# Mixer phase of a hybrid decoder layer: weight slabs loaded one call earlier, adaLN blocks split in halves and spread over the steps

## The chip, the cores and the metric

One Trainium2 chip, 8 NeuronCores. Every core runs the same program on its own 1024 of the 4 x 2048 tokens; nothing is exchanged between cores. The metric is the device time in microseconds of the slowest core.

## The reference, cut to what matters

The layer is a mixer of two branches, merged by sigmoid gates, and a squared-ReLU MLP, each behind adaLN modulation. The model width is 2048, the MLP width 8192.

```python
mod = (silu(c) @ w_ada + b_ada)[:, None, :]
sh1, sc1, g1, sh2, sc2, g2 = jnp.split(mod, 6, axis=-1)
h = layernorm(x) * (1 + sc1) + sh1
proj = h @ w_in                 # u_ssm 1024, u_pool 1024, g_a 2048, g_b 2048
z = gelu(s5(u_ssm))
y_a = (z @ w_val) * sigmoid(z @ w_gate)
y_b = pool(u_pool) @ w_pool_out
merged = sigmoid(g_a) * y_a + sigmoid(g_b) * y_b
x = layernorm(alpha * x + g1 * (merged @ w_out), ln1_g, ln1_b)
h = layernorm(x) * (1 + sc2) + sh2
x = layernorm(alpha * x + g2 * (square(relu(h @ w_ff1)) @ w_ff2), ln2_g, ln2_b)
```

`mod` depends on the sequence alone: six vectors of 2048, for which all of w_ada (2048 x 12288, float32) has to be read.

## The kernel before, in words

The program is written as five instruction lists, one per engine; a helper adds each instruction with the semaphore waits that its inputs need, and each engine goes through its list in order. Matrices lie in HBM as float32. They are loaded by POOL's queue, which casts to bfloat16 on the way, as slabs of 128 partitions x 16 row blocks x 512 columns (2 MB in SBUF). The class WStream holds two such buffers and hands them out in turn; a load waits on POOL until the matmuls that last read its buffer are done (L122 is the line in the helper from which every transfer is issued). The bias row b_ada is loaded by SP.

The stages, one after another, most with a barrier between them: parameters and first adaLN vectors; layer norm and projection of the S5 branch; S5 scan; pooling branch; the mixer phase, which the change is about; the w_out projection with the residual; second layer norm; MLP; last layer norm.

The mixer phase is the loop over mb (four blocks of 512 output channels). A block has four steps, each with one slab: step 0 the GLU's value and gate (two half slabs of w_glu_val and w_glu_gate, 128 matmuls), step 1 the gate g_a (w_in, 128 matmuls), step 2 the pool output (w_pool_out, half a slab, 64 matmuls), step 3 the gate g_b (w_in, 128 matmuls). All matmuls are 128 x 128 weights against 512 columns into one of eight PSUM banks, written by the helper mm_group (L1051), and ScalarE and VectorE empty the banks. Behind step 3 the block computes three blocks of adaLN outputs for later stages with ada_block: 512 columns of g1 (to slot[0], a part of the tile BIG), of the second shift and of the second scale (through ada_vec_a to modA). An ada_block takes a slab of w_ada through the same two buffers, 16 matmuls with the replicated vector crep as weights (L419), and one addition of the bias on VectorE (L423); ada_vec_a adds a multiplication with the identity (L433) and a reduction (L436) that turn a row into a column. A barrier follows the four blocks; behind it the w_out slabs and the residual x are loaded.

The order of work on POOL is the order of the calls of load in the program: the four slabs of the block, three w_ada slabs, the next block.

```python
def load(self, parts):
    i = self.nxt
    self.nxt = (self.nxt + 1) % len(self.bufs)
    ...
        ops.append(self.k.dma("pool", dst_fn(buf), src, deps=[self.rel_op[i]]))
```

Of the kernel before, what the change touches and what calls it, by code (L numbers as in the profile page):

```python
# [7 lines left out]
BF16 = mybir.dt.bfloat16  # L8
I32 = mybir.dt.int32
ALU = mybir.AluOpType  # L10
AF = mybir.ActivationFunctionType
AX = mybir.AxisListType

D = 2048
# [202 lines left out]
def wsrc(w, r0, nrows, c0, ncols):  # L217
    return w[r0:r0 + nrows, c0:c0 + ncols].rearrange("(kc p) n -> p kc n", p=128)


def build(debug=None):
# [9 lines left out]
    w_ada = din("w_ada", [D, 6 * D])  # L231
    b_ada = din("b_ada", [1, 6 * D])
    w_in = din("w_in", [D, 6144])
# [8 lines left out]
    w_val = din("w_glu_val", [1024, D])  # L242
    w_gate = din("w_glu_gate", [1024, D])
    w_pool = din("w_pool", [1024, 256])
    pool_scale = din("pool_scale", [1024])
    w_pool_out = din("w_pool_out", [1024, D])
# [18 lines left out]
    with es:  # L265
        k = K(nc, es)
        banks = Banks(k)
        ws = WStream(k, 2)

        HT = k.sb([128, 16, 1024], BF16, name="HT")  # L270
        BIG = k.sb([128, 45056], BF16, name="BIG")
        RB = k.sb([128, 17408], BF16, name="RB")
        identf = k.sb([128, 128], F32, name="identf")
# [22 lines left out]
        def carve(reg, off, n, dt):  # L296
            v = reg[:, off // 2:(off + n) // 2]
            return v.bitcast(dt) if dt != BF16 else v
# [749 lines left out]
        def mm_group(bk, fr_, n_k, lhs_fn, rhs_fn, deps):  # L1048
# [3 lines left out]
                            [fr_] + list(deps) if kc == 0 else (), signal=(kc == n_k - 1))  # L1052
            return last

        for mb in range(4):
            c0 = mb * 512
            buf, dops, bi = ws.load([(lambda b_: b_[:, 0:8, :], wsrc(w_val, 0, 1024, c0, 512)), (lambda b_: b_[:, 8:16, :], wsrc(w_gate, 0, 1024, c0, 512))])
            last = None
            stepA = {}
            for m in range(4):  # L1060
# [11 lines left out]
                    s1_free[si] = o2  # L1072
                    stepA[(m, half)] = o2
            ws.release(bi, last)
            buf, dops, bi = ws.load([(lambda b_: b_[:], wsrc(w_in, 0, D, 2048 + c0, 512))])
            for m in range(4):
                for half in range(2):
                    hs = slice(half * 512, (half + 1) * 512)
# [6 lines left out]
                    s1_free[si] = o2  # L1085
                    stepA[(m, half)] = o2
            ws.release(bi, last)
            buf, dops, bi = ws.load([(lambda b_: b_[:, 0:8, :], wsrc(w_pool_out, 0, 1024, c0, 512))])
            stepB = {}
            for m in range(4):  # L1090
                for half in range(2):
# [4 lines left out]
                    banks.rel(bg, o1)  # L1096
                    stepB[(m, half)] = o1
            ws.release(bi, last)
            buf, dops, bi = ws.load([(lambda b_: b_[:], wsrc(w_in, 0, D, 4096 + c0, 512))])
            fin = []  # L1100
            for m in range(4):
                for half in range(2):
# [9 lines left out]
                    fin.append(o3)  # L1112
            ws.release(bi, last)
            AB_free[0] = fin
            g1_ops.append(ada_block(2 * D + mb * 512, dst=slot[0][:, mb * 512:(mb + 1) * 512]))
            o_sh2 += ada_vec_a(3, lambda blk: modA[:, 2, 4 * blk:4 * blk + 4], blks=(mb,))
            o_sc2 += ada_vec_a(4, lambda blk: modA[:, 3, 4 * blk:4 * blk + 4], blks=(mb,))
        k.barrier()

        if debug == "merged":  # L1120
# [181 lines left out]
```

How the kernel before makes its waits and increments, by code:

```python
        def run(engine, ws=ws, fn=fn, sem=sem):  # L93
            for (s, v) in ws:
                engine.wait_ge(s, v)
            ins = fn(engine)
            if sem is not None:
                ins.then_inc(sem, 1)
# [20 lines left out]
        def run(engine, ws=ws, s=s, out=out, in_=in_, kw=kw):  # L119
            for (ss, v) in ws:
                engine.wait_ge(ss, v)
            engine.dma_start(out=out, in_=in_, **kw).then_inc(s, 16)
# [7 lines left out]
        def run(engine, ws=ws):  # L130
            for (s, v) in ws:
                engine.wait_ge(s, v)
```

## Time and profile before

| What | Value |
|---|---|
| two runs | 3006.02 and 3298.01 us, median 3152.01 |
| the profiled execution | 3011.7 us, span of its slowest core (core 6) 3010.2 us |
| TensorE matmuls busy | 1852.3 us, 62% of the span |
| VectorE, ScalarE, GpSimd busy | 36%, 13%, 4% |
| loaded by POOL's queue | 164.11 MB written, packets' time 38.1% of 16 engines' span |
| HBM read | 367.28 MB on this core |

The profiled execution is read on its slowest core. Its own time is the span and 1.5 us around it. Times in the rows are microseconds from the span's start; a matmul group's busy time is the sum over pipelined instructions, and some matmul records are missing.

### The profile page before, as it was taken

The page shows a single profiled execution, that of the slowest core. Times are in us where ns is not written, and L with a number is a line of the kernel's source. Part 1 is how long each engine was busy: PE and PEld are TensorE (multiplying, and loading weights), DVE is VectorE, ACT ScalarE, POOL GpSimd, SP SyncE. Part 2 cuts the span into 40 slices and gives each one's busy share as a digit, 9 for nine tenths or more (in the row PEclk, how much of TensorE's full clock was granted, in tenths as well). Part 3 has the DMA queues.
Part 4 walks back from the last instruction along what each step waited for, and adds up shares of the span by engine and source line. Part 5 has one row for each costly group of instructions (what it writes and reads, how often), then busy time and mean ns, then how long its engine had stood idle before and what let it go on. Part 6 is the DMA issues. An engine that isn't in the chain of part 4 may idle for free.

```text
span 3010.2 us, 24898 instructions; the slowest of 8 cores (2976.8 to 3010.2 us)
## 1 busy us (share of the span) xinstructions
PE 1852.3 (62%) x8837; PEld 863.6 (29%) x9000; DVE 1079.6 (36%) x1787; ACT 380.1 (13%) x661; POOL 130.0 (4%) x97
## 2 busy tenths in 40 slices
PE   2302353154211456778686839559999999999950
PEld 1101121022111222323232314224444444444420
DVE  2587344544555151212121203534431321321343
ACT  0011121021111111101010100231001001001001
POOL 0000000000000000000000000000000000000013
PEclk8655676577555677979898959779999999999975
DMA  8900610010000414575757583666456456556512
GB/s 127 138 4 1 126 43 0 28 70 14 0 0 0 63 29 74 80 112 80 113 79 114 87 199 56 112 98 82 64 79 84 68 73 84 74 69 82 84 56 84
DMA packets 172713, 213.18 MB, mean 71 GB/s; under 512 B 3000, under 2 KB 164272, under 8 KB 167856
## 3 DMA queue, kind: packets, MB, share of 16 engines
q0 software_dynamic: 162128, 164.11, 38.1%
q1 hardware_dynamic: 10464, 47.47, 5.3%
q8 instruction: 75, 1.23, 0.2%
q14 instruction: 46, 0.38, 0.0%
HBM read 367.28 MB, written 8.39 MB: 125 GB/s over the span
## 4 chain that ended last, share of the span: by engine, by line
PE 55%; DVE 19%; DMA 15%; issue 5%; ACT 4%; POOL 1%; DVEq 1%; SPq 0%; ACTq 0%; POOLq 0%
PE bank L1051 44%; DMA s_wb<-w_ada 6%; PE bank L714 5%; DMA s_wb<-w_in 4%; DMA s_wb<-w_glu_gate 3%; DVE s_BIG L829 2%; PE bank L419 2%; DVE s_stat L663 2%; PE bank L961 2%; DMA s_wb<-w_out 1%; POOL s_BIG L1238 1%; DVE s_HT L688 1%; DVE s_BIG L1239 1%; DVE s_BIG L615 1%; ACT s_BIG L787 1%
## 5 line engine op out<-in xcount | busy, mean ns | idle before, releaser
L1051 PE MATMUL bank<-s_HT,s_wb 128*128 128x512 bf16 x3008 | 664.1, 380 | 28.9 <-DMA s_wb<-w_ff 17.3
L1051 PE MATMUL bank<-s_wb,s_RB 128*128 128x512 bf16 x2508 | 553.2, 380 | 49.8 <-DMA s_wb<-w_out 41.4
L1051 PEld LDWEIGHTS bank<-s_HT,s_wb 128*128 128x128 bf16 x3072 | 300.9, 98 | 391.0 <-issue 31.1
L1051 PEld LDWEIGHTS bank<-s_wb,s_RB 128*128 128x128 bf16 x2560 | 250.8, 98 | 352.2 <-issue 53.0
L419 PE MATMUL bank<-s_wb,s_crep 128*128 128x512 bf16 x374 | 127.7, 511 | 188.4 <-DMA s_wb<-w_ada 184.4
L714 PE MATMUL bank<-s_wb,s_HT 128*128 128x512 bf16 x496 | 141.9, 450 | 120.7 <-DVE s_HT L688 91.7
L1051 PE MATMUL bank<-s_BIG,s_wb 128*128 128x512 bf16 x756 | 176.7, 395 | 33.4 <-DMA s_wb<-w_glu_gate 32.8
L1202 DVE TENSOR_TENSOR s_RB<-s_RB 128x512 bf16<-128x512 bf16 x128 | 54.2, 425 | 379.8 <-ACT s_RB L1200 379.8
L1222 DVE TENSOR_TENSOR s_BIG<-bank,s_BIG 128x512 f32<-128x512 f32 x128 | 88.5, 692 | 250.1 <-PE bank L1051 250.0
L1200 ACT ACTIVATE s_RB<-bank 128x512 bf16<-128x512 f32 x128 | 76.4, 597 | 724.2 <-PE bank L1051 705.9
L419 PEld LDWEIGHTS bank<-s_wb,s_crep 128*128 128x128 bf16 x384 | 46.7, 125 | 267.0 <-issue 250.5
L1051 PEld LDWEIGHTS bank<-s_BIG,s_wb 128*128 128x128 bf16 x768 | 77.4, 101 | 132.5 <-issue 48.8
L714 PEld LDWEIGHTS bank<-s_wb,s_HT 128*128 128x128 bf16 x512 | 56.3, 112 | 201.5 <-issue 163.2
L1224 DVE TENSOR_TENSOR s_BIG<-s_BIG 128x512 f32<-128x512 f32 x128 | 88.7, 693 | 13.3
L903 PE MATMUL bank<-s_BIG 64*128 64x128 bf16 x64 | 14.6, 300 | 123.1 <-DVE s_BIG L851 123.1
L663 DVE BATCH_NORM_STATS2 s_stat<-s_BIG 128x6 f32<-128x512 f32 x128 | 78.9, 679 | 16.7 <-DMA s_BIG<-x_prev 10.7
L423 DVE TENSOR_TENSOR s_ADA<-bank,s_ADA 128x512 f32<-128x512 f32 x16 | 11.1, 692 | 202.5 <-PE bank L419 198.4
L122 POOL DMA_DIRECT2D s_wb<-w_ff x32 | 36.6, 1143 | 848.7 <-PE bank L1051 818.3
L678 PE MATMUL bank<-s_identb,s_BIG 128*128 128x128 bf16 x256 | 18.5, 230 | 87.2 <-DVE s_BIG L737 87.2
L961 PE MATMUL bank<-s_HT,s_wb 128*128 128x512 bf16 x248 | 58.2, 390 | 21.8 <-DMA s_wb<-w_in 21.4
L1070 DVE TENSOR_TENSOR s_BIG<-bank,s_BIG 128x512 f32<-128x512 f32 x32 | 22.1, 692 | 134.4 <-ACT s_BIG L1068 134.4
L1109 DVE TENSOR_TENSOR s_BIG<-s_BIG 128x512 f32<-128x512 f32 x32 | 22.2, 692 | 130.0 <-ACT s_BIG L1107 130.0
(198 smaller groups left out, 1390.5 us busy)
## 6 DMA issues: line engine op xcount, KB each, us to landing
s_wb<-w_ff POOLq DMA_DIRECT2D x32, 2048.0 KB, 17.5
s_wb<-w_ada POOLq DMA_DIRECT2D x24, 2048.0 KB, 24.4
s_wb<-w_in POOLq DMA_DIRECT2D x12, 2048.0 KB, 16.1
s_BIG<-x_own SPq DMA_DIRECT2D x16, 1024.0 KB, 6.1
s_BIG<-x_prev SPq DMA_DIRECT2D x8, 1024.0 KB, 5.8
s_wb<-w_out POOLq DMA_DIRECT2D x4, 2048.0 KB, 27.0
out<-s_BIG SPq DMA_DIRECT2D x8, 1024.0 KB, 3.9
s_ADA<-b_ada SPq DMA_DIRECT2D x24, 256.0 KB, 7.5
```

The lines of the kernel that those rows point to most:

```text
L122: engine.dma_start(out=out, in_=in_, **kw).then_inc(s, 16)
L419: last = k.op("pe", lambda e, kc=kc, bk=bk, buf=buf: e.matmul(banks.f32(bk), lhsT=crep[:, kc, :], rhs=buf[:, kc, :], start=(kc == 0), stop ...
L615: tfree = k.op("dve", lambda e, g=g, gi=gi: e.scalar_tensor_tensor(out=Tsb[:, g, :], in0=identf[:], scalar=dvec[:, g:g + 1], in1=Ttmp[:, g ...
L663: o = k.op("dve", lambda e, q=q: e.bn_stats(out=stat[:, q, :], in_=src_fn(q)), deps if q == 0 else ())
L714: last = k.op("pe", lambda e, kc=kc, bk=bk, n2=n2: e.matmul(banks.f32(bk), lhsT=hT_fn(kc), rhs=wu[n2][:, kc, :], start=(kc == 0), stop=(kc ...
L829: dvc(lambda e, gi=gi, gq=gq, nm_w=nm_w, nm_v=nm_v: e.tensor_tensor_scan(out=tm[nm_w][:, gi, 1:129], data0=m8[:, gq:gq + 1].broadcast_to([ ...
L961: last = k.op("pe", lambda e, kc=kc, m=m, half=half, bk=bk, buf=buf: e.matmul(banks.f32(bk), lhsT=buf[:, kc, m * 128:(m + 1) * 128], rhs=H ...
L1051: last = k.op("pe", lambda e, kc=kc: e.matmul(banks.f32(bk), lhsT=lhs_fn(kc), rhs=rhs_fn(kc), start=(kc == 0), stop=(kc == n_k - 1)), [fr_ ...
L1200: o1 = k.op("act", lambda e, bk=bk, ri=ri: e.activation(out=rl[ri], in_=banks.f32(bk), func=AF.Relu), [last, rl_free[ri]])
L1202: o2 = k.op("dve", lambda e, ri=ri, f=f, hs=hs: e.tensor_tensor(out=aT[:, f, hs], in0=rl[ri], in1=rl[ri], op=ALU.mult), [o1, a_free[0]])
L1222: o1 = k.op("dve", lambda e, bk=bk, ti=ti, ns=ns: e.tensor_tensor(out=tf[ti], in0=banks.f32(bk), in1=slot[0][:, ns], op=ALU.mult), [last, ...
L1224: o2 = k.op("dve", lambda e, ti=ti, j=j, ns=ns: e.tensor_tensor(out=xres[:, j, ns], in0=xres[:, j, ns], in1=tf[ti], op=ALU.add), [o1, r2_o ...
```

## The change

The slabs of the 16 steps are listed ahead of the loop, and p5_load, called at each step, issues the load of the step's slab and of the next one where they aren't issued yet. The twelve ada_blocks behind the steps become 24 half blocks of 256 columns (ada_half). They have one weight buffer of their own, adaW (8 KB per partition, in BIG at 76 KB), and use half of the bias tile. They are placed behind the matmuls of each step: two behind step 0 (g1), two behind step 1 (second shift), one behind step 2 and one behind step 3 (second scale).

```diff
+        def p5_load(idx):
+            for i_ in (idx, idx + 1):
+                if i_ < 16 and i_ not in p5_loaded:
+                    p5_loaded[i_] = ws.load(p5_specs[i_])
+            return p5_loaded[idx]
+
+        adaW = carve(BIG, 76 * KB, 8 * KB, BF16).rearrange("p (a b) -> p a b", a=16)
+        adaW_free = [None]
+
+        def ada_half(n0, dst):
+            d_w = k.dma("pool", adaW, wsrc(w_ada, 0, D, n0, 256), deps=[adaW_free[0]])
+            d_b = k.dma("sp", bada[:, 0:256], b_ada[:, n0:n0 + 256].broadcast_to([128, 256]), deps=[state["bada_free"]])
+            bk, fr = banks.get()
+            last = None
+            for kc in range(16):
+                last = k.op("pe", lambda e, kc=kc, bk=bk: e.matmul(banks.f32(bk)[:, 0:256], lhsT=crep[:, kc, :], rhs=adaW[:, kc, :], start=(kc == 0), stop=(kc == 15)),
+                            [fr, o_crep, d_w] if kc == 0 else (), signal=(kc == 15))
+            adaW_free[0] = last
+            o = k.op("dve", lambda e, bk=bk, dst=dst: e.tensor_tensor(out=dst, in0=banks.f32(bk)[:, 0:256], in1=bada[:, 0:256], op=ALU.add), [last, d_b, state["modbc_free"]])
+            banks.rel(bk, o)
+            state["bada_free"] = o
+            return o
...
+        def ada_p5(mb, step):
+            if step == 0:
+                for hb in (2 * mb, 2 * mb + 1):
+                    g1_ops.append(ada_half(2 * D + hb * 256, slot[0][:, hb * 256:(hb + 1) * 256]))
+            elif step == 1:
+                for hb in (2 * mb, 2 * mb + 1):
+                    o_sh2.append(ada_half_a(3, 2, hb))
+            elif step == 2:
+                o_sc2.append(ada_half_a(4, 3, 2 * mb))
+            else:
+                o_sc2.append(ada_half_a(4, 3, 2 * mb + 1))
+
         for mb in range(4):
             c0 = mb * 512
-            buf, dops, bi = ws.load([(lambda b_: b_[:, 0:8, :], wsrc(w_val, 0, 1024, c0, 512)), (lambda b_: b_[:, 8:16, :], wsrc(w_gate, 0, 1024, c0, 512))])
+            buf, dops, bi = p5_load(4 * mb + 0)
...
             ws.release(bi, last)
-            buf, dops, bi = ws.load([(lambda b_: b_[:], wsrc(w_in, 0, D, 2048 + c0, 512))])
+            ada_p5(mb, 0)
+            buf, dops, bi = p5_load(4 * mb + 1)
...
             AB_free[0] = fin
-            g1_ops.append(ada_block(2 * D + mb * 512, dst=slot[0][:, mb * 512:(mb + 1) * 512]))
-            o_sh2 += ada_vec_a(3, lambda blk: modA[:, 2, 4 * blk:4 * blk + 4], blks=(mb,))
-            o_sc2 += ada_vec_a(4, lambda blk: modA[:, 3, 4 * blk:4 * blk + 4], blks=(mb,))
+            ada_p5(mb, 3)
```

ada_half_a is ada_half into half of modbc with the same multiplication and reduction behind it. Steps 2 and 3 are edited as step 1.

## Rows read from the trace of the kernel before

**Rows 1.** The page: chain that ended last, by line; one group with its idle time.

```profile
PE bank L1051 44%; DMA s_wb<-w_ada 6%; PE bank L714 5%; DMA s_wb<-w_in 4%; DMA s_wb<-w_glu_gate 3%; DVE s_BIG L829 2%; PE bank L419 2%; DVE s_stat L663 2%; PE bank L961 2%; DMA s_wb<-w_out 1%; POOL s_BIG L1238 1%; DVE s_HT L688 1%; DVE s_BIG L1239 1%; DVE s_BIG L615 1%; ACT s_BIG L787 1%
...
L419 PE MATMUL bank<-s_wb,s_crep 128*128 128x512 bf16 x374 | 127.7, 511 | 188.4 <-DMA s_wb<-w_ada 184.4
```

**Rows 2.** Waits of TensorE, 1159.7 to 1757: us in total, times, longest.

```profile
PE bank L419 <- DMA s_wb<-w_ada: 112.6, 8, 19.8
PE bank L1051 <- DMA s_wb<-w_glu_gate: 32.8, 4, 20.5
PE bank L1051 <- DMA s_wb<-w_in: 8.3, 4, 3.7
```

**Rows 3.** Timeline of TensorE, mixer phase: start, busy us, count, [idle before].

```profile
1159.71 30.64 PE L1051 MATMUL bank<-s_BIG,s_wb 128*128 128x512 bf16 x126 [20.47 <-DMA s_wb<-w_glu_gate]
...
1343.92 27.79 PE L1051 MATMUL bank<-s_HT,s_wb 128*128 128x512 bf16 x125
1371.55 13.98 PE L1051 MATMUL bank<-s_BIG,s_wb 128*128 128x512 bf16 x63
...
1415.26 3.62 PE L419 MATMUL bank<-s_wb,s_crep 128*128 128x512 bf16 x16
1438.71 5.22 PE L419 MATMUL bank<-s_wb,s_crep 128*128 128x512 bf16 x16 [19.83 <-DMA s_wb<-w_ada]
1454.02 3.57 PE L419 MATMUL bank<-s_wb,s_crep 128*128 128x512 bf16 x8 [10.09 <-DMA s_wb<-w_ada]
...
1464.19 30.29 PE L1051 MATMUL bank<-s_BIG,s_wb 128*128 128x512 bf16 x126 [4.09 <-DMA s_wb<-w_glu_gate]
...
1746.98 6.37 PE L419 MATMUL bank<-s_wb,s_crep 128*128 128x512 bf16 x16 [7.40 <-DMA s_wb<-w_ada]
```

**Rows 4.** Stretches of 2 us: last three columns granted clock, DMA share, GB/s.

```profile
1420.00:1422.00 2.00, 0.00 (x0) 0.00 (x0) 0.00 (x0) 0.00 (x0) 0.64 (x1) 0.88 1.18 170
...
1428.00:1430.00 2.00, 0.00 (x0) 0.00 (x0) 0.00 (x0) 0.00 (x0) 0.00 (x0) 0.50 1.04 155
...
1442.00:1444.00 2.00, 1.92 (x9) 0.69 (x7) 0.00 (x0) 0.00 (x0) 0.00 (x0) 1.00 1.12 161
```

**Rows 5.** Timeline of POOL: the issues of three w_ada slabs.

```profile
1232.33 1.14 POOL L122 DMA_DIRECT2D s_wb<-w_ada  x1 [12.66 <-PE bank L1051]
...
1416.23 1.15 POOL L122 DMA_DIRECT2D s_wb<-w_ada  x1 [28.95 <-PE bank L1051]
1419.49 1.14 POOL L122 DMA_DIRECT2D s_wb<-w_ada  x1 [2.12 <-PE bank L419]
```

**Rows 6.** DMA issues, 1141 to 1757: count, KB each, median us to landing.

```profile
s_wb<-w_ada POOLq DMA_DIRECT2D x12, 2048.0 KB, 21.7
s_wb<-w_in POOLq DMA_DIRECT2D x8, 2048.0 KB, 15.1
...
s_wb<-w_pool_out POOLq DMA_DIRECT2D x4, 1024.0 KB, 8.2
```

**Rows 7.** DMA issues, whole span: the slab with 256 columns.

```profile
s_wb<-w_pool POOLq DMA_DIRECT2D x1, 512.0 KB, 5.8
```

**Rows 8.** The chain that ended last, end of the phase: start, us, what.

```profile
1753.60 0.70 DVE s_ADA L423
...
1757.81 36.47 DMA s_wb<-w_out
```

**Rows 9.** Timeline of TensorE, pooling branch: groups of 16 matmuls with 16 columns.

```profile
1029.93 0.55 PE L970 MATMUL bank<-s_tail,s_wb 128*128 128x16 bf16 x16
1030.34 7.07 PE L961 MATMUL bank<-s_HT,s_wb 128*128 128x512 bf16 x31
```

**Rows 10.** Span and mean granted clock of two cores.

```profile
core 1: 2978.1 us, clock 0.804
...
core 6: 3010.2 us, clock 0.798
```

More of the change, by code:

```diff
@@ L1053, in mm_group @@
             return last
+        p5_specs = []
+        for mb_ in range(4):
+            c0_ = mb_ * 512
+            p5_specs.append([(lambda b_: b_[:, 0:8, :], wsrc(w_val, 0, 1024, c0_, 512)), (lambda b_: b_[:, 8:16, :], wsrc(w_gate, 0, 1024, c0_, 512))])
+            p5_specs.append([(lambda b_: b_[:], wsrc(w_in, 0, D, 2048 + c0_, 512))])
+            p5_specs.append([(lambda b_: b_[:, 0:8, :], wsrc(w_pool_out, 0, 1024, c0_, 512))])
+            p5_specs.append([(lambda b_: b_[:], wsrc(w_in, 0, D, 4096 + c0_, 512))])
@@ new lines, in build @@
+        p5_loaded = {}
+        def p5_load(idx):
[18 more added lines that the diff above has]
+            return o
@@ new lines, in ada_half_a @@
+        def ada_half_a(vi, mrow, hb):
+            o = ada_half(vi * D + hb * 256, modbc[:, 0:256])
+            o2 = k.op("dve", lambda e: e.tensor_tensor(out=dtmp[:, 0:256].rearrange("p (a b) -> p a b", a=2), in0=modbc[:, 0:256].rearrange("p (a b) -> p a b", a=2),
+                                                      in1=identf[:].unsqueeze(1).broadcast_to([128, 2, 128]), op=ALU.mult), [o])
+            o3 = k.op("dve", lambda e: e.tensor_reduce(out=modA[:, mrow, 2 * hb:2 * hb + 2], in_=dtmp[:, 0:256].rearrange("p (a b) -> p a b", a=2), axis=AX.X, op=ALU.add), [o2])
+            state["modbc_free"] = o3
+            return o3
@@ L1087, in build @@
             ws.release(bi, last)
-            buf, dops, bi = ws.load([(lambda b_: b_[:, 0:8, :], wsrc(w_pool_out, 0, 1024, c0, 512))])
+            ada_p5(mb, 1)
+            buf, dops, bi = p5_load(4 * mb + 2)
             stepB = {}
@@ L1098, in build @@
             ws.release(bi, last)
-            buf, dops, bi = ws.load([(lambda b_: b_[:], wsrc(w_in, 0, D, 4096 + c0, 512))])
+            ada_p5(mb, 2)
+            buf, dops, bi = p5_load(4 * mb + 3)
             fin = []
```

## Prediction

> **What bounds the kernel now.** I read the page first: its chain and its costliest groups [rows 1]. TensorE's matmuls of the helper mm_group (L1051) carry 44% of the span; of the waits on a transfer the largest is for w_ada slabs, 184.4 us of idle time ahead of the adaLN matmuls (L419) over the whole kernel. Then the list of waits of TensorE, for the mixer phase alone [rows 2]: there the adaLN matmuls wait 112.6 us in 8 waits, the GLU slab 32.8 us (20.5 of them ahead of the first block, which the change leaves alone), the w_in slabs 8.3 us. So 112.6 + 12.3 + 8.3 = 133.2 us of idle TensorE lie inside the phase. The timeline shows where [rows 3]: inside a block the four slabs' matmuls follow each other without a gap that matters (128 matmuls from 1343.92 to 1371.55, 27.63 us or 0.2159 us each), the first adaLN matmuls of a block start at once, the second wait 19.83 us, the third 10.09 and the next GLU slab 4.09. The wait that ends last there is always a transfer: the same two buffers carry all seven slabs, a w_ada slab occupies one for 16 matmuls (3.62 us) and takes 21.7 us from issue to landing [rows 6].
>
> The idle time costs the clock too. With TensorE idle from 1418.9 the granted clock falls from 1.00 to 0.50, 2.4 to 1.2 GHz, and it is back at 1.00 in the stretch from 1442 [rows 4]. Such a group takes 5.22 to 6.37 us in place of 3.62, the GLU group that follows 30.29 in place of 27.8 [rows 3].
>
> The phase runs from 1159.71 to the issue of w_out at 1757.81 [rows 3, 8], 598.1 us. Its sum: 4 x 448 matmuls at 0.2159 = 386.8; 192 adaLN matmuls at the same rate = 41.4; idle 133.2; the tail from TensorE's end (1746.98 + 6.37) to the issue 4.5. The 32.2 us left are twelve restarts at the lower clock (the first GLU group, eight adaLN groups, three GLU groups), 2.7 us each.
>
> **The change, part by part.** *Prefetch of the next slab.* I cost it at nothing. POOL's queue is not held by the matmuls that stand before a load in the program, only by its own waits, so the kernel before is already one slab ahead: w_ada was issued at 1232.33 [rows 5], when the pool slab's buffer came free, and in every block its first matmuls follow those of the w_in slab without a wait (1415.26, [rows 3]). Calling load earlier in the program text changes only what stands ahead of it in that queue, and what now stands ahead is a new waiting load (below). Beside it a load keeps its cover: 27.6 us of matmuls against 15.1 us to landing for w_in.
>
> *The adaLN blocks.* Twelve w_ada slabs become 24 half slabs with a buffer of their own (one buffer). The column count is the same, and so is the matmul time if 256 columns take half of 512: 24 x 16 x 0.108 = 41.4 us. The new weights of each matmul don't set a floor above that: 16 matmuls of 16 columns, each with its own weights, passed in 0.41 us (1029.93 to 1030.34) [rows 9]. VectorE does twice as many adds, multiplies and reductions on half the width (0.70 us at full width, [rows 8]), SP issues 24 bias rows instead of 12 and POOL 24 loads; all lie beside matmuls, and what they cost if that cover went is under a microsecond each.
>
> *The new wait.* Since there is one buffer, load number n+1 waits on POOL for the matmuls of half slab n. Where a step has one half slab (steps 2 and 3) its load is issued before that step's matmuls and hides. Where it has two (steps 0 and 1), the second is issued only when the first's matmuls are done, and TensorE has nothing else to do: its next instruction in order is that half slab. Queued behind this load on POOL is the prefetch of slab n+2; its buffer is free by then, so it goes out one microsecond later and has 27.6 us of matmuls to land in. Exposed is thus a whole transfer of half a slab, twice a block, eight times in all.
>
> What such a transfer takes no row shows, so it is bounded. From below, w_pool_out, half the bytes of a w_ada slab: 8.2 us median [rows 6]. From above, a full w_ada slab: 21.7 us. Between them: w_pool has 1024 pieces (128 partitions x 8 row blocks) of the same 256 columns, half as many as a half slab, and takes 5.8 us [rows 7], so two of it at most 11.6. From w_pool's 0.5 MB to w_pool_out's 1 MB the time grows by 2.4 us, which leaves 3.4 us that don't grow with the bytes; with these a w_in slab scales to (15.1 - 3.4)/2 + 3.4 = 9.3 and a w_ada slab to 12.6. I read the w_ada slab's longer time as that of a queue with another slab issued 3.3 us behind it (1416.23 and 1419.49, [rows 5]) that moves 155 GB/s at that point [rows 4]; the new half slab also has a load right behind it, though one burst is shorter. I take 10.5, midway between 9.3 and 11.6. Ahead of it stands 0.6 us from the last matmul to the issue (1415.26 + 3.62 to 1419.49, [rows 3, 5]). So 8 x 11.1 = 88.8 us idle. Step 2's half slab is queued behind a w_in slab and has 14 us of matmuls as cover; I allow it 1 us, 4 in all. Eight long gaps bring eight restarts, and the first GLU group one: 9 x 2.7 = 24.3. The GLU groups of blocks 1 to 3 now start without a gap.
>
> *The end.* The w_ada slabs that end the phase today (the last one's wait is 7.40 us, [rows 3]) are gone from there; the last half slab was fetched under the w_in group. Tail: three VectorE operations of half the width less 1 us, 3.4.
>
> Sum after: 386.8 + 41.4 + 88.8 + 4 + 24.3 + 3.4 = 548.7, against 598.1: 49.4 us less. Nothing behind the phase is touched; w_out and the residual still wait for the barrier and land 36.5 us later [rows 8]. The profiled execution took 3011.7 us, 3010.2 of them the span of core 6, the slowest [rows 10]. 3011.7 - 49.4 = 2962.3, say 2962. The two runs shown have a median of 3152.0; the profiled execution lies at the shorter one (3006.0), and the forecast is made against it.
>
> **The rivals.** *A, the half slab lands as if alone.* 8.2 us, as w_pool_out with the queue otherwise empty: 8 x 8.8 = 70.4 idle and none in step 2, a sum of 526.3, 71.8 us less: 2940. For it: at steps 0 and 1 POOL's queue is drained, unlike today. Against it: all eight cores come to this point at nearly the same time (spans 32 us apart, [rows 10]), and w_pool_out's load had nothing behind it. The Trainium skill's page "DMA: Bandwidth & Descriptors" (section "Anatomy of one DMA — SWDGE (gpsimd) path") gives a DMA issued from POOL 2.0 us fixed plus its bytes at 436 GB/s, an estimate of 6.8 us for the 2.1 MB that a half slab reads; the gain would then be about 84 us. The row of a transfer of that size shows 8.2, so the fit is too short here already.
>
> *B, given back at w_out.* All cores' w_out and residual loads already take 36.5 us where w_in takes 15.1. The cores fall into two sets today, 25 us apart in span [rows 10]; if the change brings them together, these loads collide, and the wait may grow by half, 18 us: gain 31, 2981. Against it: both sets run the same steps and lose the same waits.
>
> *C, slower.* A half slab takes as long as a whole one, because the number of pieces (2048), not their bytes, sets the time: 8 x 22.3 = 178 idle, and step 2's half slab then lands some 12 us late behind its w_in slab, 48: sum 682, 84 us more, 3096. It decides from the exposed transfer alone: the change breaks even where it takes (598.1 - 455.9 - 4)/8 - 0.6 = 16.7 us. For it: 24 such transfers have twice the pieces. Against it: w_pool's 1024 pieces of this width took 5.8 us, w_pool_out's 1024 of twice the width 8.2, so the bytes do count.
>
> That the change does not do what it says is true of its first half, and is in the sum.
>
> **How the numbers follow.** The forecast holds for landings from 9.3 to 12.6 us (gains of 59 to about 30): 0.58. A: 0.29. B: 0.09. C: 0.04. The range takes in A's 2940 and B's 2981 and some 10 us of spread on either side: 2930 to 2992. Two per cent, about what a measurement of this kernel can tell from no change, is 60 us. Faster by more needs a landing below some 9.3 us: A and a little of the forecast, 0.30; slower by more needs C almost whole: 0.03; within: 0.67.
>
> **What would show it.** Right: eight waits of TensorE on w_ada in the phase, near 11 us each, all in steps 0 and 1, none ahead of a GLU group but the first; nine restarts at half clock; w_out issued near 1708. Wrong in the term of the transfer: the same eight waits, near 9 or 17. Wrong in the mechanism: waits on w_in or w_pool_out slabs, which would mean that the prefetch is held on POOL behind the waiting half slab, or waits in steps 2 and 3. B would show as a w_out wait above 45 us.

## The result, and the profile after

| What | Before | After |
|---|---|---|
| median of all runs | 3010.2 us (10 runs) | 2992.0 us (11 runs) |
| the profiled execution | 3011.7 us | 2986.0 us |
| span of the slowest core (core 6 in both) | 3010.2 us | 2984.4 us |
| mixer phase, first GLU group to the issue of w_out | 598.1 us | 574.7 us |

The ratio of after to before is 0.9934, with an interval of 0.9919 to 0.9949: 0.66% or 20 us faster, a difference within 2%. Each kernel has some executions that are several per cent longer; the ratios leave them out. The forecast was 2962 us with a range up to 2992. The median of 2992.02 us lies just beyond the upper end of that range, and the gain is less than half of the 49 us forecast.

First the list of waits of TensorE for a transfer, as in [rows 2], from 1150 to 1760 us: us in total, times, longest.

```profile
PE bank L1079 <- DMA s_BIG<-w_ada: 118.3, 11, 15.3
PE bank L1051 <- DMA s_wb<-w_glu_gate: 20.1, 1, 20.1
```

The three kinds of wait have become one. The waits for w_in are gone, and of those for the GLU slab only the one ahead of the first block is left. The w_ada wait, however, has grown from 112.6 us in 8 waits to 118.3 in 11. The timeline of TensorE on core 6 shows them (start, busy us, instructions, idle before), as in [rows 3]; this is block 0.

```profile
1158.72 29.47 PE L1051 MATMUL bank<-s_BIG,s_wb 128*128 128x512 bf16 x126 [20.07 <-DMA s_wb<-w_glu_gate]
1188.03 1.91 PE L1079 MATMUL bank<-s_BIG,s_crep 128*128 128x256 bf16 x16
1202.90 3.57 PE L1079 MATMUL bank<-s_BIG,s_crep 128*128 128x256 bf16 x16 [12.96 <-DMA s_BIG<-w_ada]
1206.62 27.57 PE L1051 MATMUL bank<-s_HT,s_wb 128*128 128x512 bf16 x125
1234.03 1.91 PE L1079 MATMUL bank<-s_BIG,s_crep 128*128 128x256 bf16 x16
1251.20 3.42 PE L1079 MATMUL bank<-s_BIG,s_crep 128*128 128x256 bf16 x16 [15.26 <-DMA s_BIG<-w_ada]
1254.67 13.76 PE L1051 MATMUL bank<-s_BIG,s_wb 128*128 128x512 bf16 x62
1271.58 3.47 PE L1079 MATMUL bank<-s_BIG,s_crep 128*128 128x256 bf16 x16 [3.15 <-DMA s_BIG<-w_ada]
1274.88 27.79 PE L1051 MATMUL bank<-s_HT,s_wb 128*128 128x512 bf16 x125
1302.51 1.91 PE L1079 MATMUL bank<-s_BIG,s_crep 128*128 128x256 bf16 x16
1304.26 27.79 PE L1051 MATMUL bank<-s_BIG,s_wb 128*128 128x512 bf16 x125
...
1727.32 1.91 PE L1079 MATMUL bank<-s_BIG,s_crep 128*128 128x256 bf16 x16
1771.43 18.87 PE L1051 MATMUL bank<-s_wb,s_RB 128*128 128x512 bf16 x74 [42.20 <-DMA s_wb<-w_out]
```

Behind steps 0 and 1 the first half slab is there at once and the second is waited for. Behind step 2 there is a short wait, behind step 3 none, and the GLU group of block 1 (1304.26) starts without a gap. A half slab takes 1.91 us at the full clock and 3.57 behind an idle stretch. The eight waits behind steps 0 and 1 come to 108.7 us, 13.6 each; three behind step 2 make up the other 9.6. The timeline of POOL says why the second half is late:

```profile
1190.48 1.16 POOL L122 DMA_DIRECT2D s_BIG<-w_ada  x1 [45.98 <-PE bank L1079]
1191.63 0.88 POOL L122 DMA_DIRECT2D s_wb<-w_pool_out  x1
1207.28 1.14 POOL L122 DMA_DIRECT2D s_BIG<-w_ada  x1 [14.77 <-PE bank L1079]
...
1733.46 2.28 POOL L122 DMA_DIRECT2D s_wb<-w_out  x2 [31.84 <-issue]
```

POOL issues the second half at 1190.48, when the first one's matmuls (L1079) release the only buffer, half a microsecond after these end; 12.4 us later TensorE starts on it. The core then waits for w_out much as before (42.20 us on TensorE here, 41.44 before).

### The profile page after: what moved, and what is told of

Read it like the earlier page. It is cut to its first block, busy times and chain, and to the rows that moved or that the text cites. A ratio compares the mean times of both kernels' runs of the same rounds, so it can differ in the third digit from the quotient of the medians.

```text
span 2984.4 us, 25471 instructions; the slowest of 8 cores (2953.1 to 2984.4 us)
## 1 busy us (share of the span) xinstructions
PE 1841.2 (62%) x9026; PEld 885.1 (30%) x9192; DVE 1083.6 (36%) x1815; ACT 380.1 (13%) x661; POOL 143.8 (5%) x109
## 4 chain that ended last, share of the span: by engine, by line
PE 57%; DVE 19%; DMA 13%; issue 5%; ACT 4%; POOL 1%; DVEq 1%; ACTq 0%; POOLq 0%; SPq 0%
PE bank L1051 45%; DMA s_BIG<-w_ada 5%; PE bank L714 5%; DMA s_wb<-w_ada 3%; DVE s_stat L663 2%; DVE s_BIG L829 2%; PE bank L1079 2%; PE bank L961 2%; DMA s_wb<-w_in 2%; DMA s_wb<-w_out 1%; POOL s_BIG L1291 1%; DVE s_HT L688 1%; PE bank L419 1%; DVE s_BIG L1292 1%; DMA s_wb<-w_glu_gate 1%
## 5 line engine op out<-in xcount | busy, mean ns | idle before, releaser
L1051 PE MATMUL bank<-s_HT,s_wb 128*128 128x512 bf16 x3008 | 664.4, 380 | 19.9 <-DMA s_wb<-w_ff 16.2
L1051 PE MATMUL bank<-s_BIG,s_wb 128*128 128x512 bf16 x750 | 168.0, 382 | 21.0 <-DMA s_wb<-w_glu_gate 20.1
L1079 PE MATMUL bank<-s_BIG,s_crep 128*128 128x256 bf16 x384 | 63.0, 335 | 118.4 <-DMA s_BIG<-w_ada 118.3
L419 PE MATMUL bank<-s_wb,s_crep 128*128 128x512 bf16 x185 | 64.7, 521 | 74.2 <-DMA s_wb<-w_ada 70.1
L1277 DVE TENSOR_TENSOR s_BIG<-s_BIG 128x512 f32<-128x512 f32 x128 | 88.7, 693 | 13.3
L1079 PEld LDWEIGHTS bank<-s_BIG,s_crep 128*128 128x128 bf16 x384 | 44.6, 118 | 136.9 <-issue 122.3
L663 DVE BATCH_NORM_STATS2 s_stat<-s_BIG 128x6 f32<-128x512 f32 x128 | 78.8, 678 | 16.7 <-DMA s_BIG<-x_prev 10.6
L829 DVE TENSOR_TENSOR_SCAN s_BIG<-s_m,s_BIG 128x128 f32<-128x128 f32 x128 | 62.0, 484 | 13.7 <-DVE s_BIG L829 0.5
```

Source lines behind the costliest of these rows:

```text
L419: last = k.op("pe", lambda e, kc=kc, bk=bk, buf=buf: e.matmul(banks.f32(bk), lhsT=crep[:, kc, :], rhs=buf[:, kc, :], start=(kc == 0), stop ...
L663: o = k.op("dve", lambda e, q=q: e.bn_stats(out=stat[:, q, :], in_=src_fn(q)), deps if q == 0 else ())
L829: dvc(lambda e, gi=gi, gq=gq, nm_w=nm_w, nm_v=nm_v: e.tensor_tensor_scan(out=tm[nm_w][:, gi, 1:129], data0=m8[:, gq:gq + 1].broadcast_to([ ...
L1051: last = k.op("pe", lambda e, kc=kc: e.matmul(banks.f32(bk), lhsT=lhs_fn(kc), rhs=rhs_fn(kc), start=(kc == 0), stop=(kc == n_k - 1)), [fr_ ...
L1079: last = k.op("pe", lambda e, kc=kc, bk=bk: e.matmul(banks.f32(bk)[:, 0:256], lhsT=crep[:, kc, :], rhs=adaW[:, kc, :], start=(kc == 0), st ...
L1277: o2 = k.op("dve", lambda e, ti=ti, j=j, ns=ns: e.tensor_tensor(out=xres[:, j, ns], in0=xres[:, j, ns], in1=tf[ti], op=ALU.add), [o1, r2_o ...
```

## The experiments

Every exposed wait is read in the same way below: the mean over the second half slabs of steps 0 and 1, eight on each of the eight cores. In the changed kernel this is 14.3 us (13.2 to 15.2 by core; single waits from 11.7 to 21.5, on core 6 the 13.6 above). The forecast had 11.1. Runs with one execution are compared by this mean rather than by their time.

The theories for the long transfer: Q, the next slab, queued right behind it, shares its bandwidth; P, its pieces are 512 bytes long in place of 1 KB; R, rows of w_ada lie 48 KB apart, those of w_pool_out 8 KB; B, the bias row issued with it is in its way; H, none of these, but what all eight cores load at once.

**Does the prefetch alone bring anything?** e7_earlycall is the kernel before with the loads called one step earlier within each block, and nothing else.

```diff
+                if i_ // 4 == idx // 4 and i_ not in p5_loaded:
+                    p5_loaded[i_] = ws.load(p5_specs[i_])
...
-            buf, dops, bi = ws.load([(lambda b_: b_[:], wsrc(w_in, 0, D, 2048 + c0, 512))])
+            buf, dops, bi = p5_load(4 * mb + 1)
```

> The kernel before with the calls of load moved one step earlier inside each block and nothing else. The order of the loads and what each waits for stay the same, so theory and rival differ plainly: as costed, nothing changes, ratio 0.998 to 1.002; if the early call prefetches anything that POOL did not fetch before, the w_in and GLU waits (8.3 and 12.3 us) shrink, up to 0.7% faster.

Ratio to before 0.9999, interval 0.9988 to 1.0011. The waits of TensorE in the phase answer to [rows 2] line by line:

```profile
PE bank L419 <- DMA s_wb<-w_ada: 114.3, 8, 19.1
PE bank L1051 <- DMA s_wb<-w_glu_gate: 33.0, 4, 18.9
PE bank L1051 <- DMA s_wb<-w_in: 7.6, 4, 4.4
```

The early call by itself is worth nothing. e6_noprefetch takes it out of the changed kernel instead.

```diff
-            for i_ in (idx, idx + 1):
+            for i_ in (idx,):
```

> The changed kernel with p5_load loading the asked slab alone. If the call ahead is worth something only because a waiting half slab now stands in POOL's queue, the slabs of steps 1 and 2 are issued behind the second half slab and TensorE waits for them: 10 us for w_in, 6 for w_pool_out, 8 for the second w_in of a block, some 95 us in all; execution about 3080, slower than before the change. If the call ahead is worth nothing here either, as it was costed, the execution stays at 2985.

3074.0 us against a median of 3011.1 before: 63 us slower than before and 82 more than the changed kernel. The waits of its slowest core:

```profile
PE bank L1079 <- DMA s_BIG<-w_ada: 128.2, 10, 19.8
PE bank L1051 <- DMA s_wb<-w_in: 53.7, 7, 9.4
PE bank L1051 <- DMA s_wb<-w_pool_out: 6.0, 4, 1.5
```

The slabs are waited for again, 59.7 us in eleven waits, because POOL's queue is in order and the half slab that waits for its buffer stands ahead of them (in block 0 the w_in load goes out at 1190.57, right behind the half slab's at 1189.44). The two halves of the change thus depend on each other: the half slabs with one buffer need the early call, which alone does nothing.

**What makes the exposed transfer long?** The windows of 2 us put the transfer beside the w_pool_out transfer from which the forecast had its lower bound: as many bytes, and issued at nearly the same place (1190.90). Columns: time, then busy us of PE, PEld, DVE, ACT, POOL, the granted clock, the DMA share, GB/s. First the kernel after, then before.

```profile
1192.00:1194.00 2.00, 0.00 (x0) 0.00 (x0) 0.00 (x0) 0.00 (x0) 0.51 (x1) 0.72 0.59 48
1194.00:1196.00 2.00, 0.00 (x0) 0.00 (x0) 0.00 (x0) 0.00 (x0) 0.00 (x0) 0.50 1.01 101
1196.00:1198.00 2.00, 0.00 (x0) 0.00 (x0) 0.00 (x0) 0.00 (x0) 0.00 (x0) 0.50 1.23 141
1198.00:1200.00 2.00, 0.00 (x0) 0.00 (x0) 0.00 (x0) 0.00 (x0) 0.00 (x0) 0.50 1.40 188
```

```profile
1192.00:1194.00 2.00, 2.00 (x11) 0.88 (x10) 0.00 (x0) 0.05 (x1) 0.00 (x0) 1.00 0.67 81
1194.00:1196.00 2.00, 2.00 (x11) 0.87 (x9) 0.69 (x1) 0.55 (x1) 0.00 (x0) 1.00 1.19 195
```

The final rate is the same, some 200 GB/s; the difference is the start. Before, 195 GB/s are moved in the second stretch; after, 101 there, and 188 only in the fourth. The figures hold all transfers of the core, after the change the bias row's packets up to 1196.4 too, so for the half slab alone the start is slower still. The slab behind is not yet among them: in the packet records of core 6 its first piece starts at 1200.2, 2.3 us before the half slab's last one ends. e1_alone takes it away: the slabs of steps 2 and 3 are held until the half slab ahead of them was used.

```diff
...
-                    p5_loaded[i_] = ws.load(p5_specs[i_])
+                    p5_loaded[i_] = ws.load(p5_specs[i_], after=adaW_free[0] if i_ % 4 in (2, 3) else None)
```

> The changed kernel, with the load of the next slab held until the second half slab of steps 0 and 1 has been used, so that this half slab is alone in POOL's queue. Theory Q (the exposed transfer is long because the slab issued 1.1 us behind it shares the 16 engines): the eight waits fall from 13.6 us each to about 9.3, landing 8.5 to 9. Theory P (it is long because a half slab moves in 2048 pieces of 512 bytes): they stay at 12 to 14. Theory H (the eight cores share the memory's bandwidth at that moment): they fall by at most the bytes that are no longer asked for, 11 to 13. In every theory step 2's half slab, now behind a later w_in slab, waits longer, 8 to 12 us a block in place of 3, so the total time is the same or up to 20 us longer.

Mean wait 13.8, a miss for Q as the cause: cores 6 and 7 fell to 11.3 and 11.9, the other six stayed at 13.9 to 15.3. The execution took 3037.2 us (before, on that chip: 3011.3), because the w_in slab of step 3 now goes out just ahead of step 2's half slab, which then waits 15.12, 20.05, 17.18 and 10.87 us on core 6. e2_wide changes the shape instead: 512 columns of the first 1024 rows, as many bytes in pieces of 1 KB. It leaves out the lower half of w_ada, reading other weights in its place.

```diff
-            d_w = k.dma("pool", adaW, wsrc(w_ada, 0, D, n0, 256), deps=[adaW_free[0]])
+            d_w = k.dma("pool", adaW.rearrange("p a b -> p (a b)").rearrange("p (a b) -> p a b", a=8), wsrc(w_ada, 0, 1024, n0, 512), deps=[adaW_free[0]])
```

> The changed kernel, with each half slab read as 512 columns of the first 1024 rows of w_ada in place of 256 columns of all 2048: the same bytes in 1024 pieces of 1 KB. The adaLN vectors then hold other sums; the instructions on the engines are the same. Theory P (pieces): the eight waits fall from 13.6 us to 10 or less and step 2's wait goes, phase about 35 us shorter. Theory Q (the slab behind shares the engines): they stay at 12.5 to 13.6. Theory H (bandwidth of the memory): they stay too, since the bytes are the same.

Mean wait 12.1, between the two values named; time 2969.6. e3_alone_wide has both edits.

```diff
+                    p5_loaded[i_] = ws.load(p5_specs[i_], after=adaW_free[0] if i_ % 4 in (2, 3) else None)
...
+            d_w = k.dma("pool", adaW.rearrange("p a b -> p (a b)").rearrange("p (a b) -> p a b", a=8), wsrc(w_ada, 0, 1024, n0, 512), deps=[adaW_free[0]])
```

> Both edits at once: half slabs of 512 columns by 1024 rows (other sums in the adaLN vectors), and the next slab held until the second half slab has been used. If P and Q together are the whole cause, the transfer is that of w_pool_out alone and lands 8.2 us after its issue, the eight waits are 8.8 to 9 us. If H has a part, they stay above 10.

12.4, 3015.7 us: in the mean, holding the slab adds nothing, and 12.4 lies where H was expected (above 10). The shape is worth about 2.2 us, and 12.1 is still far from w_pool_out's 8.2 + 0.6 = 8.8 ([rows 6]). Next the row distance: e8_pitch loads the half slabs from w_out (rows 8 KB apart) in pieces of 512 bytes, e9_wide_pitch in pieces of 1 KB. Both multiply by weights that aren't those of adaLN. They change more than the distance: the half slabs of a block now read the same columns of w_out again, and with the 1 KB pieces the exposed half slab reads just what the one before it read. What that is worth was not tried apart.

```diff
-            d_w = k.dma("pool", adaW, wsrc(w_ada, 0, D, n0, 256), deps=[adaW_free[0]])
+            d_w = k.dma("pool", adaW, wsrc(w_out, 0, D, n0 % D, 256), deps=[adaW_free[0]])
```

> The changed kernel with the half slabs read from w_out (rows of 2048 numbers) in place of w_ada (rows of 12288): the same 2048 pieces of 512 bytes written, the adaLN vectors hold other sums. Theory R (the transfer is long because w_ada's rows lie 48 KB apart in memory): the mean wait of the exposed half slabs over all cores falls from 14.3 us to 10.5 or less. Theories P and H, which go by pieces and by the bytes that all cores ask for, leave it at 13.5 to 14.5.

```diff
-            d_w = k.dma("pool", adaW, wsrc(w_ada, 0, D, n0, 256), deps=[adaW_free[0]])
+            d_w = k.dma("pool", adaW.rearrange("p a b -> p (a b)").rearrange("p (a b) -> p a b", a=8), wsrc(w_out, 0, 1024, n0 // 512 * 512 % D, 512), deps=[adaW_free[0]])
```

> The changed kernel with each half slab read as 512 columns of the first 1024 rows of w_out: now the same pieces, the same row distance and the same bytes as the w_pool_out slab (the adaLN vectors hold other sums). Pieces alone brought the mean wait of the exposed half slabs over all cores from 14.3 to 12.1 us, the row distance alone to 12.1. If the two add up and are the cause (P and R), the mean is 10 or less. If they are one and the same saving and the rest comes from outside the core's own queue (H) or from the slab behind (Q), it stays at 11.5 to 12.1.

e8: 12.1 (2970.4 us), e9: 11.2 (2986.9). Both fall between the values named. e10_all_three adds to e9 the held slab of e1:

```diff
+                    p5_loaded[i_] = ws.load(p5_specs[i_], after=adaW_free[0] if i_ % 4 in (2, 3) else None)
...
+            d_w = k.dma("pool", adaW.rearrange("p a b -> p (a b)").rearrange("p (a b) -> p a b", a=8), wsrc(w_out, 0, 1024, n0 // 512 * 512 % D, 512), deps=[adaW_free[0]])
```

> As the run with both, and the next slab held until the second half slab has been used: a transfer alike to w_pool_out's in everything and alone in its queue, which took 8.2 us in the kernel before. If P, R and Q are the whole cause, the mean wait is 8.8 to 9.3 us. What it lies above that is H, the other cores' transfers at that moment, 10.5 to 12.

11.9 (3019.3 us), in the range named for H: with P, R and Q taken away, 3 us over w_pool_out's load were left. The changed kernel's transfers between 1188 and 1192 us, by issuing queue, show one more difference (columns: ns of one, from first to last start):

```profile
L122 POOL DMA_DIRECT2D s_BIG<-w_ada x1: 1157/1157/1157, 1190.5 to 1190.5; - x1
L122 SPq DMA_DIRECT2D s_ADA<-b_ada x1: 328/328/328, 1190.6 to 1190.6; - x1
```

The half slab's bias row, 1 KB copied to 128 partitions, is issued 0.1 us behind it, since both wait for the same point. In the packet records of core 6 its 128 packets run from 1191.9 to 1196.4 us at 44 to 804 ns each (178 in the median); the slab's pieces start at 1193.5, 3.0 us behind their issue, where w_pool_out's before the change started 1.6 us behind theirs. e12_bias_late was to move that row behind the half slab's matmuls, e13_all_four adds this to e10.

```diff
-            d_b = k.dma("sp", bada[:, 0:256], b_ada[:, n0:n0 + 256].broadcast_to([128, 256]), deps=[state["bada_free"]])
...
+            d_b = k.dma("sp", bada[:, 0:256], b_ada[:, n0:n0 + 256].broadcast_to([128, 256]), deps=[state["bada_free"], last])
```

> The changed kernel, with each half slab's bias row (b_ada, 128 copies of 1 KB on SP's queue) issued only when the half slab's matmuls are done, in place of beside the half slab's load; TensorE does not need it, VectorE's addition waits for it. Theory B (the exposed transfer is long because the bias row's packets hold the 16 engines for the first 2 to 4 us): the mean wait of the exposed half slabs over all cores falls from 14.3 to about 12 us, the phase by some 15 to 20 us. Without B it stays at 14.3, and VectorE's later addition can only cost.

```diff
...
+            d_w = k.dma("pool", adaW.rearrange("p a b -> p (a b)").rearrange("p (a b) -> p a b", a=8), wsrc(w_out, 0, 1024, n0 // 512 * 512 % D, 512), deps=[adaW_free[0]])
...
+            d_b = k.dma("sp", bada[:, 0:256], b_ada[:, n0:n0 + 256].broadcast_to([128, 256]), deps=[state["bada_free"], last])
```

> All four at once: half slabs in the form of the w_pool_out slab (512 columns of the first 1024 rows of w_out, other sums in the adaLN vectors), the next slab held back, the bias row held back. If P, R, Q and B are the whole cause, the transfer is now w_pool_out's own, the mean wait is 8.8 to 9.5 us, against 11.9 with the first three. If the other cores' transfers (H) make up the rest, it stays at 10.5 or more.

e12: 13.1 (ratio 0.9925, 0.9900 to 0.9951), e13: 11.3 (3011.3 us). Neither tells anything of B, as the same view of e12 shows (its slowest core, two half slabs, 1170 to 1210 us):

```profile
L122 SPq DMA_DIRECT2D s_ADA<-b_ada x2: 328/328/328, 1186.0 to 1201.6; - x2
L122 POOL DMA_DIRECT2D s_BIG<-w_ada x2: 1142/1150/1157, 1186.5 to 1202.4; - x2
```

The row of the first half, now behind its matmuls, goes out at the very point that frees the buffer for the second: the collision only changed its partner. The design was wrong. It does give a measure of the noise, since e12 kept a row beside the load and its mean wait still differs by 1.2 us from the changed kernel's; smaller differences between single profiles aren't to be read. It is an upper measure, because the row now goes out half a microsecond ahead of the load (1186.0 and 1186.5) and not 0.1 behind it. e14_bias_early takes the two halves of the bias tile in turn, so that the rows go out at the start of the step, 27 us ahead. e15_all_four_b adds this to e10.

```diff
...
+            bias = bada[:, wi * 256:wi * 256 + 256]
+            d_b = k.dma("sp", bias, b_ada[:, n0:n0 + 256].broadcast_to([128, 256]), deps=[bias_free[wi], None if wi else adaW_free[0]])
```

> Holding the bias row back moved the first half slab's row onto the second half slab's load instead of taking it away, so B is still untested. Here the bias tile's two halves are taken in turn and every row is issued at the start of a step, so that no bias row is in flight beside an exposed half slab. Theory B: the mean wait of the exposed half slabs over all cores falls from 14.3 to 11.5 us or less, the phase by 20 to 30 us, execution about 2965. Without B: 13 to 14.3 us, as with the row held back.

```diff
...
+            d_w = k.dma("pool", adaW.rearrange("p a b -> p (a b)").rearrange("p (a b) -> p a b", a=8), wsrc(w_out, 0, 1024, n0 // 512 * 512 % D, 512), deps=[adaW_free[0]])
...
+            d_b = k.dma("sp", bias, b_ada[:, n0:n0 + 256].broadcast_to([128, 256]), deps=[bias_free[wi], None if wi else adaW_free[0]])
```

> The run with all four, with the bias rows issued at the start of the steps: now nothing stands beside the exposed transfer, which has w_pool_out's form. In the run before, the bias row's packets ran from 1198 to 1201 on one core and the slab's own moved at their full rate only from 1202 on. If P, R, Q and B are the whole cause, the mean wait is 8 to 9 us, against 11.3. If the other cores' transfers (H) are the rest, it stays at 10.5 or more.

e14: 12.6, between the values named (four of the cores at 11.2 to 11.6); ratio 0.9910, 0.9879 to 0.9941, against 0.9934 for the change: the intervals overlap, and step 2's waits on core 6 grew from 9.6 to 15.7 us in all. e15: 10.15, again between the values named, from 8.9 to 12.2, the same on every core (10.0 to 10.3); its execution took 2990.1 us. It is the lowest of all, 4.2 us under the changed kernel and 1.8 under e10, of which B is the only difference, and still 1.3 above 8.8.

| Kernel | differs by | mean exposed wait, us |
|---|---|---|
| after | | 14.3 |
| e1 | slab behind held (Q) | 13.8 |
| e14 | bias row early (B) | 12.6 |
| e2, e8 | 1 KB pieces (P); rows 8 KB apart (R) | 12.1; 12.1 |
| e9, e10 | P, R; P, R, Q | 11.2; 11.9 |
| e15 | P, R, Q, B | 10.15 |

P, R and B are each worth about 2 us alone, not far above the noise of 1.2, though B's share comes twice (e14, and e15 against e10) and all three together stand well clear of it; they give less than their sum. Beside another difference P and R give less, hardly or not at all above that noise: P 0.9 (e9 against e8) and 1.4 (e3 against e1), R 0.9 (e9 against e2) and 0.5 (e10 against e3). P also halves the number of pieces, which wasn't tried apart. Q is worth nothing readable in the mean: three pairs with and without it differ by -0.5, +0.3 and +0.7.

That mean hides a pattern. In every profiled execution on record, the two cores of each pair (0 and 1, 2 and 3, 4 and 5, 6 and 7) have spans 18 to 41 us apart. In the changed kernel the odd cores have the shorter ones, and they alone have long waits, always in step 0 of blocks 1 to 3: these twelve are 17.5 to 21.5 us, 19.7 in the mean; the other 52 have a mean of 13.1 and none is over 17.0. It goes with the place in the pair and not with the odd number: in e14 core 4 has the shorter span of its pair, and core 4 has the long waits (15.6 to 19.7) where core 5 has 11.1 to 11.2. Core 7 of the changed kernel, blocks 0 and 1 (TensorE, POOL, and stretches of 2 us with clock, DMA share and GB/s at the end):

```profile
1182.84 3.57 PE L1079 MATMUL bank<-s_BIG,s_crep 128*128 128x256 bf16 x16 [12.09 <-DMA s_BIG<-w_ada]
1327.41 3.55 PE L1079 MATMUL bank<-s_BIG,s_crep 128*128 128x256 bf16 x16 [21.19 <-DMA s_BIG<-w_ada]
```

```profile
1171.30 1.15 POOL L122 DMA_DIRECT2D s_BIG<-w_ada  x1 [41.82 <-PE bank L1079]
1306.83 1.14 POOL L122 DMA_DIRECT2D s_BIG<-w_ada  x1 [28.22 <-PE bank L1079]
```

```profile
1169.00:1171.00 2.00, 1.75 (x17) 1.32 (x14) 0.77 (x2) 0.60 (x1) 0.00 (x0) 1.00 0.00 0
1177.00:1179.00 2.00, 0.00 (x0) 0.00 (x0) 0.00 (x0) 0.00 (x0) 0.00 (x0) 0.50 1.32 166
1304.00:1306.00 2.00, 2.00 (x19) 1.57 (x16) 0.67 (x1) 0.60 (x1) 0.00 (x0) 1.00 0.00 0
1316.00:1318.00 2.00, 0.00 (x0) 0.00 (x0) 0.00 (x0) 0.00 (x0) 0.00 (x0) 0.50 1.06 111
```

The same load, with the same bias row and slab beside it, is issued both times on a core that moves nothing (0 GB/s), and the second time it gets 111 GB/s where the first got 166. Nor is it the part of w_ada that is read: core 6 waits 13.98 us at the same place. So what makes these twelve long seems to lie outside the core's own transfers, as H would have it; that it is the other core of the pair is not shown, since no run changed what that core does. With the slab held back, the waits in those twelve places are shorter (14.3 in e1) and the others longer (13.7): the -0.5 is a balance of the two. Without the twelve places the changed kernel stands at 13.1, e14 at 11.5, e2 at 11.2, e8 at 11.3, e9 at 10.7 and e15 at 10.1, so the order of P, R and B in the table does not rest on them.

**Can the exposed wait be removed?** e5_twobuf gives the half slabs a second buffer, so that both are loaded under the step's matmuls.

```diff
...
+            wi = adaW_n[0] % 2
+            adaW_n[0] += 1
+            adaW = adaWs[wi]
+            d_w = k.dma("pool", adaW, wsrc(w_ada, 0, D, n0, 256), deps=[adaWs_free[wi]])
```

> The changed kernel with a second weight buffer for the half slabs (8 KB per partition more); load n then waits for the matmuls of half slab n-2, not n-1. If the wait on the single buffer is the cause, no half slab is fetched with TensorE idle any more: the eight waits of 13.6 us go. What is left is queueing: the two half slabs of step 1 come behind w_pool_out, step 2's behind a w_in slab, step 0's behind a w_in slab, in all some 60 us of waits of 3 to 9 us in place of 118. Phase 575 to about 505, execution about 2915. If transfers bound the phase whatever the buffers, under 25 us are gained over the changed kernel.

2914.9 us, ratio 0.9683, 0.9662 to 0.9704, as expected. Its waits in the phase:

```profile
PE bank L1084 <- DMA s_BIG<-w_ada: 35.9, 7, 12.4
...
PE bank L1084 <- DMA s_adaW<-w_ada: 11.2, 3, 5.3
```

e4_spread keeps the one buffer but uses a half slab in the middle and at the end of steps 0, 1 and 3, and none in step 2. Each is issued as soon as the one before was used.

```diff
...
+                if m == 1:
+                    ada_use()
+                    ada_issue()
             ws.release(bi, last)
+            ada_use()
+            ada_issue()
...
```

> The changed kernel with the same 24 half slabs and the one buffer, but each half slab's matmuls in a place of their own: in the middle and at the end of steps 0, 1 and 3, none in step 2, and each half slab's load issued right behind the matmuls of the one before, ahead of the next slab (behind it at the end of step 1). Between two half slabs lie at least 64 matmuls, 13.8 us. If the exposed wait behind the single buffer is what the change lost, TensorE's waits on w_ada fall from 118 us to under 15 and the eight restarts at half clock go: phase 575 to about 445 us, execution about 2850 to 2870. If the transfers themselves bound the phase (54.5 MB at the 100 to 140 GB/s of a crowded stretch are 390 to 545 us), the waits move to the w_in and GLU slabs and the gain over the changed kernel stays under 60 us.

2917.9 us, ratio 0.9694, 0.9668 to 0.9719: a gain of the same size, though some 50 us or more short of what was expected. Its waits:

```profile
PE bank L1094 <- DMA s_BIG<-w_ada: 38.8, 13, 7.4
...
PE bank L1051 <- DMA s_wb<-w_in: 10.5, 3, 5.0
```

Half a step is 14 us of matmuls, about what a half slab takes to land, so it still comes up to 7.4 us late. e11_spread_two has both, and the bias halves in turn.

```diff
...
+            wi = adaW_n[0] % 2
...
+            d_w = k.dma("pool", adaWs[wi], wsrc(w_ada, 0, D, n0, 256), deps=[adaWs_free[wi]])
...
+                if m == 1:
+                    ada_use()
+                    ada_issue()
```

> The half slabs spread over the steps as in the earlier run, with the second weight buffer as well and the bias tile's two halves taken in turn: a half slab's load now has at least 128 matmuls, 27.6 us, to land in. If transfers of 12 to 16 us against 13.8 us of cover were what was left there (13 waits, 38.8 us), these go; the w_in slab of step 3 (13.8 us of cover) still waits 3 to 5 us a block. Phase about 455 us in place of 502, execution about 2875, 4.5% under the kernel before. If the memory's bandwidth bounds the phase by now, the waits move to the other slabs and the execution stays above 2905.

2885.4 us, ratio 0.9555, 0.9479 to 0.9630. Its waits, and from the timeline of TensorE the end of step 0 and the first half of step 1 (core 0):

```profile
PE bank L1052 <- DMA s_wb<-w_in: 29.4, 6, 8.3
...
PE bank L1101 <- DMA s_BIG<-w_ada: 3.9, 1, 3.9
```

```profile
1177.68 13.98 PE L1052 MATMUL bank<-s_BIG,s_wb 128*128 128x512 bf16 x62
1191.49 1.91 PE L1101 MATMUL bank<-s_adaW,s_crep 128*128 128x256 bf16 x16
1193.24 13.98 PE L1052 MATMUL bank<-s_HT,s_wb 128*128 128x512 bf16 x63
1207.05 1.91 PE L1101 MATMUL bank<-s_BIG,s_crep 128*128 128x256 bf16 x16
```

```profile
1631.95 2.28 POOL L122 DMA_DIRECT2D s_wb<-w_out  x2 [48.61 <-issue]
```

The half slabs stand between matmuls at the full clock, with no wait but the very first. The phase takes 476 us (1155.98 to 1631.95) in place of 574.7. It is 4.4% faster than the kernel before and 3.6% faster than the change (2885.4 over 2992.0). What is late now is w_in, 29.4 us; its cause wasn't tried.

## Why the prediction was right or wrong

Right in direction, and right in what waits and why it is issued late. The time was missed, and the likeliest case (landings from 9.3 to 12.6 us) did not hold. The step that failed is the term of the exposed transfer: it was taken as 10.5 us, scaled from transfers that are not like it, and the runs show 13.0 on core 6 and 13.7 over all cores. A second step failed beside it: the cover of step 2's half slab.

- *What bounds the phase*: waits on transfers, right. e11 takes nearly all of the w_ada waits away, and the phase shrinks by 99 us against the change.
- *Prefetch costed at nothing*: right (e7, 0.9999). Its cover for the load behind the waiting one is needed: without it 59.7 us of waits on slabs come back (e6).
- *Eight exposed transfers in steps 0 and 1, issued 0.6 us behind the matmuls*: right (8 waits, 0.54 us), with GLU groups 1 to 3 free of gaps, as forecast. But there are three waits more, in step 2 (below).
- *The exposed transfer, taken as 10.5 us*: this is the term that failed. On core 6 it landed after 13.0 us (13.6 less 0.6). Together with 0.6 us it gave 11.1 a wait and 88.8 in all; measured are 13.6 and 108.7, so 19.9 us of the miss. Over all cores the mean landing, 14.3 less 0.6 or 13.7, lies above the 12.6 that was the top of the likeliest case. The rows that set 9.3 and 11.6 were of transfers that differ from this one in what counts: w_in and w_pool_out have 1 KB pieces and nearer rows, and neither has a bias row issued in the same tenth of a microsecond. The w_pool row has the short pieces, but from rows 1 KB apart, and was loaded by itself. P, R and B each shortened the wait in a run. The prediction gave the w_ada slab's longer time to the slab queued behind it; that is Q, and for the half slab the runs don't bear it out. For the whole w_ada slab it was not tried. The gain that goes with the 6.8 us in rival A is 83 us by the prediction's own terms, not 84.
- *Step 2 at 4 us*: 9.6 measured, 5.6 more, from the same transfer behind a w_in slab. Waits in step 2 were one of the prediction's signs of a wrong mechanism: 14 us of matmuls were not cover enough there, by some 3 us in three blocks of four. 19.9 + 5.6 = 25.5 of the 26.0 us by which the phase (574.7 against 548.7) was missed.
- *Restarts, nine at 2.7 or 24.3 us*: 574.7 less 386.8, 41.4, 118.3 and a tail of 4.2 (below) leaves 24.0, right in sum but by luck, since the parts are others. A restart falls on a half slab and costs 1.7 us (3.57 against 1.91); with the eleven waits and the first GLU group (29.47 against 27.63) that is some 20, and about 4 us aren't assigned.
- *The end, and rival B*: the tail from TensorE's end to the issue of w_out is 4.2 us (1727.32 + 1.91 to 1733.46), 3.4 forecast; w_out lands 37.83 us after its issue in the chain, 36.47 before [rows 8], so 1.4 us were given back there and not 18. The two sets of cores, which that rival had brought together, stay apart: they are one core of each pair, 25 to 28 us apart before and 19 to 23 after. Rival A's landing of 8.2 us was the mean of no run, even with all four differences gone (10.15 less 0.6). Rival C breaks even at 16.7 us; at 13.7 the change stays on the faster side.
- *The whole*: the phase gave 23.4 us of the 25.8 by which the span of core 6 shrank; the runs together show 20.

Open: the 1.3 us between e15 and w_pool_out's 8.8, and why the same load is waited for 11.7 us at one place and 21.5 at another. H, what the other cores load at that time, would fit both, and the twelve long waits point outside the core's own transfers; but no run changed what another core loads, so H is not shown.

## What to carry to other kernels

A single staging buffer that is used twice in a row exposes a whole transfer each time: count it so, and price it from a row with the same length of pieces, the same source and the same companions in that microsecond, or take the long end. Before making such a transfer shorter (4 us of 14 here, with all differences gone), give it cover: a second buffer or half a step of matmuls between two uses took some 75 us off the changed kernel, and both together 107. On an in-order queue, as POOL's here, the early call was worth nothing (0.9999) until another load waited ahead of it, and then it was needed (82 us).

## What was not expected of the hardware

- A bias row of 128 packets of 1 KB, issued within 0.1 us of a 1 MB load, makes TensorE wait 1.7 us longer for the load (e14), 1.8 with the other differences gone (e15 against e10); both are single profiles, with a noise of up to 1.2. In the packet records its packets take 44 to 804 ns each, 218 in the mean, which shared out over 16 engines is 1.7 us.
- The length of the pieces counts at equal bytes: in the packet records the half slab's 512-byte pieces take 60 ns in the median, w_pool_out's 1 KB pieces 98, so 120 ns a kilobyte against 98; TensorE waits 2.2 us longer (e2). On this the Trainium skill's page "DMA: Bandwidth & Descriptors" (section "Anatomy of one DMA — SWDGE (gpsimd) path") would give both shapes the same time, 6.8 us as an estimate; the runs differ from it in the level (8.2 us for w_pool_out's load, [rows 6]) and in the shape. Reading w_out, with rows 8 KB apart, in place of w_ada with 48 gave as much by itself (e8), and 0.9 beside the longer pieces (e9 against e2).
- Eight cores running one program wait 11.7 to 21.5 us for the same load. The spans of the two cores of a pair (0 and 1, and so on) lie 18 to 41 us apart in every profiled execution here, and in the changed kernel all the longest waits are on the core of a pair that has the shorter span. Those cores have 8 such waits in the phase, the others 11, with sums close together (114.7 to 121.4 us).
